# A decoder step on one core: chunk scores in four column groups, and the recurrence's outputs as 32-column products

### What is the reference?

```python
# layer 0, s5_mix: diagonal complex recurrence, then
y = einsum('gpn,btgn->btgp', c_re, hr) - einsum('gpn,btgn->btgp', c_im, hi) + d_skip * u
z = gelu(y); y_b = z * sigmoid(z @ w_glu + b_glu)
# layer 0, pool_mix: for window w in (2, 4, 8, 16)
mean = (cs[rows + 1] - cs[lo]) / cnt; y_a = ((mean - u) @ w_pool[g]) * pool_scale
h = h + concatenate([y_a, y_b]) @ w_out
# layer 1, gla_chunked, one chunk
att = einsum('bhtk,bhsk,bhtsk->bhts', qc, kc, decay)       # causal
o = einsum('bhtk,bhkv->bhtv', qc * exp(bc), S) + einsum('bhts,bhsv->bhtv', att, vc)
S = exp(blast) * S + einsum('bhsk,bhsv->bhkv', kc * exp(blast - bc), vc)
```

### What does the change do?

The state-space outputs are made as 32-column products, one per step, part and block, into the four column groups of TensorE, so that channels lie in place and GELU takes two instructions a batch; the first part of them stands ahead of the wait for the scan. The skip weights are made before the first scan, the window sums directly behind the last. The pooling products go between the third and fourth step of the gate product, and the first output projection waits for the gates one by one. The inputs of the last two batches stream their columns twice. The scores are made with queries as weights, four sub-chunks in four column groups, copied by ScalarE, turned by four transposes, and masked in one instruction. The core of the diff:

```diff
-DENSE_GLU, DENSE_POOL, DENSE_OUT, DENSE_DOWN, DENSE_IN_O, DENSE_OUT_O = 8, 12, 16, 24, 32, 56
+DENSE_POOL, DENSE_GLU, DENSE_OUT, DENSE_DOWN, DENSE_IN_O, DENSE_OUT_O = 8, 12, 16, 24, 32, 56
...
+        att_raw = nc.alloc_sbuf_tensor_at("att_raw", [P, H * CH], F32,
+                                          offset=where["ring"] + 4 * (ROLL + 2 * NSQ + 2 * NSUM))[0:QR]
...
             def outputs_gelu(b):
                 act.wait_ge(y_done, b + 1)
-                y = pairs[2][:, b % 2, 0:4 * VW].rearrange("p (j m) -> p j m", j=4)
-                for jj in range(4):
-                    to = z[32 * jj:32 * jj + 32, b, :]
-                    steps = to[:, 0:NPROMPT].rearrange("p (m o) -> p o m", o=STEP)
-                    for o in range(STEP):
-                        nc.scalar.activation(steps[:, o, :], y[32 * o:32 * o + 32, jj, NSAMP:VW], ACT.Gelu_apprx_tanh)
-                    last = nc.scalar.activation(to[:, NPROMPT:T], y[0:32, jj, 0:NSAMP], ACT.Gelu_apprx_tanh)
-                last.then_inc(z_ready, 1)
+                y = pairs[2][:, b % 2, 0:STEP * VW].rearrange("p (o m) -> p o m", o=STEP)
+                nc.scalar.activation(z[:, b, 0:NPROMPT].rearrange("p (m o) -> p o m", o=STEP), y[:, :, NSAMP:VW],
+                                     ACT.Gelu_apprx_tanh)
+                nc.scalar.activation(z[:, b, NPROMPT:T], y[:, 0, 0:NSAMP], ACT.Gelu_apprx_tanh).then_inc(z_ready, 1)
...
             copy_input_weights(3)
+            place_products()
             stack_steps(3)
-            place_products()
             copy_pool(3)
...
+            for g in range(4):
+                act.wait_ge(dense_done, DENSE_POOL + g + 1)
+                nc.scalar.activation(ycat[:, g, :], banks[g % 2][:, 0:T], ACT.Copy,
+                                     scale=vecs[:, V_PSCALE + g:V_PSCALE + g + 1]).then_inc(pool_out, 1)
...
+            def raw_scores(c):
+                act.wait_ge(att_done, 2 * c + 1)
+                nc.scalar.copy(att_raw, pairs[2][0:QR, 1, 0:H * CH]).then_inc(raw_copied, 1)
...
+                means = scr[:, 512:512 + NG * NSAMP].rearrange("p (g b) -> p g b", g=NG)
+                heads = scr[:, 576:576 + NG * 16].rearrange("p (g t) -> p g t", g=NG)
+                for g in range(NG):
+                    last = v.tensor_reduce(means[:, g], pbuf[:, g, :, 16 - (2 << g):], AX.X, ALU.add)
+                link(last)
...
-                    link(v.tensor_scalar(ycat[:, g, 0:NPROMPT], new[:, 0, 16:], 1.0 / (2 * w), None, ALU.mult))
-                    link(v.tensor_tensor(ycat[:, g, 0:16], new[:, 0, 16:32], cnt[:, g, :], ALU.mult))
-                    link(v.tensor_tensor(ycat[:, g, 0:NPROMPT], ycat[:, g, 0:NPROMPT], upad[:, g, 16:],
-                                         ALU.subtract))
-                    link(v.tensor_reduce(t4[:, 0:NSAMP], pbuf[:, g, :, 16 - 2 * w:], AX.X, ALU.add))
-                    v.scalar_tensor_tensor(ycat[:, g, NPROMPT:T], t4[:, 0:NSAMP], 1.0 / (2 * w), pbuf[:, g, :, PAST],
-                                           ALU.mult, ALU.subtract).then_inc(d_ready, 1)
+                    v.tensor_tensor(heads[:, g], new[:, 0, 16:32], cnt[:, g, :], ALU.mult)
+                    v.scalar_tensor_tensor(ycat[:, g, 16:NPROMPT], new[:, 0, 32:], 1.0 / (2 * w), upad[:, g, 32:],
+                                           ALU.mult, ALU.subtract)
+                    link(v.scalar_tensor_tensor(ycat[:, g, NPROMPT:T], means[:, g], 1.0 / (2 * w), pbuf[:, g, :, PAST],
+                                                ALU.mult, ALU.subtract))
+                    v.tensor_tensor(ycat[:, g, 0:16], heads[:, g], upad[:, g, 16:32], ALU.subtract).then_inc(d_ready, 1)
...
+            skip_weights()
             for b in range(4):
                 turn_in(b)
                 scan(b)
                 turn_back(b)
-                if b == 0:
-                    skip_weights()
-
+
+            windows()
             dve.wait_ge(h_ready, 4)
...
             def mask_scores(c):
                 if c >= 2:
                     dve.wait_ge(o_done, c - 1)
-                dve.wait_ge(att_done, c + 1)
-                for i in range(NSUB):
-                    w = SUB * (i + 1)
-                    a = pairs[2][0:w, 1, 0:H * CH].rearrange("p (h t) -> p h t", h=H)[:, :, SUB * i:w]
-                    m = bc(cst[0:w, C_MASK + SUB * i:C_MASK + w].unsqueeze(1), [w, H, SUB])
-                    v.tensor_tensor(attS[0:w, c % 2, :, SUB * i:w], a, m, ALU.mult).then_inc(att_copied, 1)
+                dve.wait_ge(att_done, 2 * c + 2)
+                a = pairs[2][0:CH, 0, 0:H * P].rearrange("p (h n t) -> p h n t", h=H, t=32)[:, :, :, 0:SUB]
+                m = bc(cst[0:CH, C_MASK:C_MASK + CH].unsqueeze(1), [CH, H, CH])
+                v.tensor_tensor(attS[:, c % 2].rearrange("p h (n t) -> p h n t", t=SUB), a,
+                                m.rearrange("p h (n t) -> p h n t", t=SUB), ALU.mult).then_inc(att_copied, 1)
...
+            dve.wait_ge(so_copied, 1)
+            v.memset(pairs[2][0:QR, 1, 0:H * CH], 0.0).then_inc(att_copied, 1)
+            keys_as_rows(0)
             mask_scores(0)
-            keys_as_rows(0)
...
-                last = mm(pairs[b % 2][:, x, jj * VW:(jj + 1) * VW], wV[:, j, x, :], uS[:, j, NSAMP:],
-                          start=True, stop=True)
+                r = 2 if b >= 2 else 1
+                last = mm(pairs[b % 2][:, x, jj * VW:(jj + r) * VW].rearrange("p (r m) -> p r m", r=r), wV[:, j, x, :],
+                          bc(uS[:, j, NSAMP:].unsqueeze(1), [P, r, VW]), start=True, stop=True)
...
-                pe.wait_ge(h_ready, b + 1)
-                for jj in range(4):
+                def step_outputs(jj, o, part):
                     j = 4 * b + jj
-                    out = pairs[2][:, b % 2, jj * VW:(jj + 1) * VW]
-                    mm(out, toep[:, j, :], uS[:, j, 0:VW], start=True, stop=False)
-                    for x in range(2):
-                        last = mm(out, cP[:, j, x].rearrange("p d c -> p (d c)"), hP[:, x, j, 0:VW],
-                                  start=False, stop=(x == 1))
+                    out = pairs[2][32 * jj:32 * jj + 32, b % 2, o * VW:(o + 1) * VW]
+                    if part == 0:
+                        return mm(out, toep[:, j, 32 * o:32 * o + 32], uS[:, j, 0:VW], start=(o == 0), stop=False)
+                    return mm(out, cP[:, j, part - 1, o, :], hP[:, part - 1, j, 0:VW], start=False,
+                              stop=(part == 2 and o == STEP - 1))
+
+                for part in range(3):
+                    if part == 1:
+                        pe.wait_ge(h_ready, b + 1)
+                    for o in range(STEP):
+                        for jj in range(4):
+                            last = step_outputs(jj, o, part)
                 last.then_inc(y_done, 1)
...
+            def pool_products():
+                pe.wait_ge(late_loaded, 4 * 16)
+                for g in range(4):
+                    pe.wait_ge(d_ready, g + 1)
+                    bank_free(DENSE_POOL + g)
+                    mm(banks[g % 2][:, 0:T], wpool[:, g, :], ycat[:, g, :], start=True, stop=True).then_inc(dense_done, 1)
+
             for k in range(4):
+                if k == 3:
+                    pool_products()
                 pe.wait_ge(z_ready, k + 1)
...
+            def gate_part(k):
+                if 3 <= k < DC - 1:
+                    pe.wait_ge(gated, k - 2)
+
             for m in range(DC):
                 if m == 0:
                     pe.wait_ge(pool_out, 4)
-                    pe.wait_ge(gated, 4)
-                dense(DENSE_OUT + m, W_OUT_E, DC * m, DC, ycat)
+                dense(DENSE_OUT + m, W_OUT_E, DC * m, DC, ycat, between=None if m else gate_part)
...
             def scores(c):
                 if c == 0:
                     pe.wait_ge(dec_ready, NSUB + 1)
+                    pe.wait_ge(att_copied, 1)
                 else:
-                    pe.wait_ge(att_copied, NSUB * c)
+                    pe.wait_ge(raw_copied, scores_at(c - 1))
                 for h in range(H):
                     for i in range(NSUB):
                         w = SUB * (i + 1)
-                        at_ = h * CH + SUB * i
-                        q = qd[:, h, c * CH + SUB * i:c * CH + w]
-                        r = min(2 * i + 2, 6)
-                        last = mm(pairs[2][0:w, 1, at_:at_ + r * SUB].rearrange("p (r t) -> p r t", r=r),
-                                  kd[i][:, h, c * w:(c + 1) * w], bc(q.unsqueeze(1), [P, r, SUB]), start=True, stop=True)
+                        first = c * CH + SUB * i
+                        last = mm(pairs[2][32 * i:32 * i + SUB, 1, h * CH:h * CH + w], qd[:, h, first:first + SUB],
+                                  kd[i][:, h, c * w:(c + 1) * w], start=True, stop=True)
+                last.then_inc(att_done, 1)
+
+            def turn_scores(c):
+                pe.wait_ge(raw_copied, scores_at(c))
+                pe.wait_ge(ktr_copied, c + 1 if c == 0 else c)
```

(37 more changed lines are left out.)

### Where does the old version spend its time?

How to read it: one execution, slowest core, us unless ns; L and a number is a source line. 1 busy time by engine, 2 the same in 40 slices (tenths; PEclk the granted TensorE clock), 3 DMA queues, 4 the chain that set the end, 5 groups by cost and what they waited for, 6 DMA issues and landing times.

```text
span 848.5 us, 12504 instructions
## 1 busy us (share of the span) xinstructions
PE 815.6 (96%) x5073; PEld 734.8 (87%) x5073; DVE 499.6 (59%) x788; ACT 444.8 (52%) x655; POOL 230.9 (27%) x88
## 2 busy tenths in 40 slices
PE   7898999999999999999989999999999999999996
PEld 5797789999999999999967878779888988988975
DVE  6999533222212111248654654677799698788985
ACT  5657625443433433565532234256667478577673
POOL 4000025776875974869600000000000000000000
PEclk9997899999999999999998999999999999999998
DMA  9519026434634635544386014288699689779701
GB/s 368 136 50 64 8 99 256 150 125 176 203 140 164 224 113 199 200 165 182 135 270 259 1 39 165 98 322 313 230 372 335 242 313 347 288 264 368 280 0 53
DMA packets 39772, 163.65 MB, mean 193 GB/s; under 512 B 12617, under 2 KB 13913, under 8 KB 32161
## 3 DMA queue, kind: packets, MB, share of 16 engines
q1 hardware_dynamic: 33488, 160.58, 52.7%
q10 hardware_dynamic: 6000, 1.57, 2.3%
q0 software_dynamic: 224, 0.67, 0.2%
HBM read 156.59 MB, written 6.22 MB: 192 GB/s over the span
## 4 chain that ended last, share of the span: by engine, by line
PE 62%; issue 12%; POOL 11%; DVE 10%; ACT 3%; DMA 1%; POOLq 0%; SPq 0%; DVEq 0%; ACTq 0%
POOL w_lo L572 11%; PE pair L1701 6%; PE pair L1669 6%; PE pair L1670 6%; PE pair L1671 6%; PE pair L2129 5%; PE pair L2124 5%; PE pair L2125 5%; DVE m_lo L1030 3%; PE pair L2170 3%; PE pair L2174 3%; PE pair L2171 3%; PE pair L2107 2%; PE pair L1963 2%; PE pair L2190 2%
## 5 line engine op out<-in xcount | busy, mean ns | idle before, releaser
L572 POOL TENSOR_TENSOR w_lo<-ring,w_hi 128x2048 fp32r<-128x2048 f32 (+1 forms) x72 | 218.7, 3061 | 113.4 <-ACT w_hi L733 113.4
L1030 DVE TENSOR_TENSOR m_lo<-ring,m_hi 128x1792 fp32r<-128x1792 f32 (+1 forms) x120 | 195.1, 1647 | 37.7 <-ACT m_hi L866 36.2
L866 ACT CAST m_hi<-ring 128x1792 fp32r<-128x1792 f32 (+1 forms) x120 | 166.0, 1396 | 75.5 <-PE pair L2129 56.1
L1669 PE MATMUL pair<-x_hi,w_hi 128*128 128x280 f32 x544 | 159.8, 294 | 0.7 <-POOL w_lo L572 0.5
L1670 PE MATMUL pair<-x_lo,w_hi 128*128 128x280 f32 x544 | 158.3, 291 | 0.0
L1671 PE MATMUL pair<-x_hi,w_lo 128*128 128x280 f32 x544 | 158.2, 291 | 0.0
L733 ACT CAST w_hi<-ring 128x2048 fp32r<-128x2048 f32 x45 | 85.8, 1907 | 62.3 <-PE pair L1671 62.3
L1669 PEld LDWEIGHTS pair<-x_hi,w_hi 128*128 128x128 f32 x544 | 102.3, 188 | 4.0 <-DVE work L1298 2.2
L1670 PEld LDWEIGHTS pair<-x_lo,w_hi 128*128 128x128 f32 x544 | 102.2, 188 | 0.1
L1671 PEld LDWEIGHTS pair<-x_hi,w_lo 128*128 128x128 f32 x544 | 102.0, 188 | 0.0
L2124 PE MATMUL pair<-m_hi,xg_hi 128*128 128x448 f32 x256 | 95.2, 372 | 0.9 <-ACT xg_lo L901 0.9
(11 more groups left out here) (368 smaller groups left out, 1344.3 us busy)
## 6 DMA issues: line engine op xcount, KB each, us to landing
ring<-in_main SPq DMA_DIRECT2D x58, 1024.0 KB, 4.9
ring<-in_up SPq DMA_DIRECT2D x64, 896.0 KB, 5.2
ring<-in_down SPq DMA_DIRECT2D x56, 512.0 KB, 4.9
work<-in_sgla SPq DMA_DIRECT2D x8, 512.0 KB, 5.1
out_glas<-work SPq DMA_DIRECT2D x8, 512.0 KB, 2.9
xT<-in_xT SPq DMA_DIRECT2D x1, 1120.0 KB, 5.4
out_yT<-xn ACTq DMA_DIRECT2D x4, 132.0 KB, 1.8
out_yT<-xn SPq DMA_DIRECT2D x4, 132.0 KB, 1.8
```

The source lines that it names most:

```text
L572: last = nc.gpsimd.tensor_tensor(w_lo[i % 3][:, t, :], ring[:, i % RAW, :].rearrange("p (t m) -> p t m", m=P)[:, t, :], w_hi[i % 3][:, t, ...
L866: nc.scalar.copy(m_hi[n % NHI][:, 0:size], ringf[:, at_:at_ + size]).then_inc(hi_ready, 1)
L1030: v.tensor_tensor(m_lo[:, at_:at_ + size], ringf[:, at_:at_ + size], m_hi[n % NHI][:, 0:size].bitcast(F32), ALU.subtract).then_inc(lo_read ...
L1669: mm(out, wh, hi, start=start, stop=False)
```

### How long did it take before?

| what | value |
|---|---|
| time, median of 3 runs | 849.91 us (848.67 to 850.63) |
| profiled execution: its time, its span | 850.39 us, 848.5 us |
| TensorE busy, share of the span | 815.6 us, 96% |
| VectorE, ScalarE, GpSimd busy | 499.6, 444.8, 230.9 us |
| granted TensorE clock, 58 to 84 us / 84 to 90 us / 90 to 97 us | 0.78 / 0.50 / 0.78 |
| granted TensorE clock, 440 to 462 us / 462 to 473 us | 0.82 / 1.00 |
| GELU pieces of 32x68 on ScalarE (L688) | 64, mean 284 ns |
| score products on TensorE (L1963), third chunk | 32 instructions, 3.69 us |

### What was expected?

VectorE's four scans were taken to pace the recurrence stage and TensorE's sequence to bound the scores. Savings of 6 to 7 us and 4 us summed to 10, 849.9 to 840; with a little kept back, 840.5 us, range 835.5 to 847.

### Faster or slower?

The kernel now needs 1.6% less time.

The changed kernel takes 836.85 us (median of 4 runs, 835.28 to 837.89) against 850.27 us (848.67 to 851.59) for the kernel before: 13.4 us less, a ratio of 0.984 with a 95% interval of 0.982 to 0.987. The profiled execution took 836.26 us with a span of 834.5 us, where the one before had 850.39 and 848.5.

A forecast was written before the change was run, and what follows sets the result against it.

The forecast's parts named there:

- Everything behind it shifts: Projections, dense and expert stages follow on TensorE and should pass on the savings; a little kept back.
- The scores' term: Layer 1 scores: 32 instructions a chunk fall from 3.7 to 2.2 us; about 1 us a chunk net, 4 over four.
- The cost of transposes and handover: Scores stage: four transposes and ScalarE's and VectorE's handover return about 0.5 us of each chunk's saving.
- The skip weights: Layer 0 scan chain: moved ahead, they should fill VectorE's wait for the first inputs, saving 2.6 us.
- The output products behind the last scan: Layer 0: 64 narrow instructions taking 3.5 to 4.5 us replace 24 matmul instructions taking 5.2 us at half clock.
- Layer 0 as a whole: Recurrence stage: skip weights, output products, GELU, pooling products and gates together save 6 to 7 us.
- The way to slower: Narrow instructions don't overlap and cost 0.11 us each; blocks run late, scores gain nothing, time 860 us; chance of slower 0.07.

The follow-up runs named there:

- the scores alone: Kernel before with only the layer 1 part: scores in four column groups, ScalarE's copy, four transposes, one mask instruction; 842.71 us against 850.72, ratio 0.990.
- layer 0 without doubling: Kernel before with the layer 0 part of the change, but each input column streamed once in all batches; 845.35 us against 850.42, ratio 0.995.
- layer 0 alone: Kernel before with only the layer 0 part of the change, doubled input columns included; 844.3 us against 850.72, ratio 0.992.
- the order alone: Kernel before with layer 0's new order only: skip weights first, window sums after last scan, pooling products earlier, gates one by one; 849.23 us, ratio 0.999.
- the doubling alone: Kernel before with only the doubled input columns of batches 2 and 3; 852.88 us against 850.42, ratio 1.004.

### Why was the prediction right, and which terms were not?

The measured outcome, 13.4 us less, has two causes. The larger is the scores: the layer 1 part alone gave 8.0 us at an unchanged mean clock (0.974). A chunk's 32 score instructions fell from 3.69 to 0.67 us and its period from 11.26 to 9.09 us, on TensorE's nearly unbroken sequence; four times 2.17 us is 8.7. The second is layer 0: its part alone gave 6.4 us, and there the mean clock rose from 0.974 to 0.983; the output projection started at 97.4 to 99.6 us instead of 102.1 to 105.6. By how the kernel before's own runs vary with their clock, I estimate that some 5 of the 6.4 us go with the clock.

The prediction was 840.5 us, 835.5 to 847. Step by step:

- "Everything behind it shifts" was right. In the profiled pair the decode products of layer 1 came 2.6 us earlier (426.40 against 428.98 us), what the projection had gained (2.5), and the span fell by 14.0 us after gains of 2.5 and 10.8 in the two stages.
- The scores' term was mis-sized, and it is why the time came out below the forecast: 4 us were forecast, 8.0 measured with that part alone. The price of an instruction was taken from the decode outputs, 0.07 us at 256 streamed columns (0.55 us is how long after the 8 the next instruction started; their line shows 0.62); with 17 to 68 columns it was 0.021 us. The cost of transposes and handover, forecast at about 0.5 us a chunk, was nearer: transposes 0.58 and a wait of 0.40 us, of which 0.85 shows in the chunk's period (3.02 saved, 2.17 left). I had also put the gain down to the four column groups. With all score products in one group they still took only 1.46 us a chunk and the kernel 837.48 us; the shape of the products, 17 queries as weights and no repeated columns, made most of it.
- The skip weights were to move out of the scan chain into a wait of VectorE ahead of the first scan, for 2.6 us. The reading was unsound: "VectorE waited until 58.0" came from a chain line of TensorE, and in that execution VectorE was busy for 7.89 of the 8 us before 58 and waited 0.17. In the profiled pair the move gained nothing, the last scan's result coming at 84.57 us and before at 84.33. Yet the wait was there in all four other traces with the skip weights inside the chain, 1.8 to 2.9 us long. Their result came at 85.9 to 87.2 us, and with the skip weights first at 84.1 to 84.6 in all six. In the mean of the traces the move was worth 1.7 us at the scan, two thirds of the forecast. That it came near was partly luck, since the row it was read from doesn't show it.
- The output products behind the last scan were mis-sized the other way: 3.5 to 4.5 us forecast for 64 instructions, 2.2 us measured at half clock (87.43 to 89.62) and 1.2 at full clock in the first batch. That gain was not kept in this execution either, since halts of 7.2 us in total, gone when the pooling states were stored in long rows, put the start of that batch at 86 to 87 us though the scan's result was there at 84.57.
- Layer 0 as a whole, forecast at 6 to 7 us, gave 6.4, but not by the sum. Only the skip weights and the output products had a price in it, 2.6 and some 1 us; GELU's, the pooling products' and the gates' share, 2 to 3 us, had none. The new order alone, earlier scan included, gave about 1 us in the times. With the narrow outputs and two GELU instructions a batch it gave some 4 more, as the mean clock rose from 0.977 to 0.982. The prediction had put the clock at nothing, so that the size of this term came out right is luck. The doubled columns alone made the kernel 2.5 us slower; beside the narrow outputs they can't be told from nothing (844.3 us with them, 845.35 without).
- The way to slower, narrow instructions at 0.11 us each, did not happen: 96 of a batch took 1.72 us at full clock (67.70 to 69.42), 0.018 each.

So the total was right to 3.7 us and its range held, with one term that was half of what came and one, layer 0, that came out by way of the clock. What stays open: why the second fall of the clock in layer 1 appears in some executions and not in others (in their profiles the kernel before, also with unrepeated query columns, the scores alone and layer 0 without doubling had it; the changed kernel, layer 0 alone, the order alone, the doubling alone and the kernel before with pooling states in long rows had not), which of the narrow outputs' effects lifts the mean clock, and why the new order's earlier scan and projection in the traces left so little in the times.

### What carries over to other kernels?

Small products are priced by the columns loaded and streamed, not by their count: before adding column groups, put the narrow operand on the weights' side and drop repeated columns, and read the price from an instruction of the same width. A wait in one engine's chain doesn't show that the next engine was idle; look at that engine's own wait before moving work into the "gap", and in more than one execution: the wait here was 0.17 us in one and 1.8 to 2.9 in four others. Where the granted clock moves between its two levels, compare mean clocks over all runs, and several executions for a milestone: a single pair of traces put the start of the projection 2.5 us earlier, where three against three put it 5.3, and a shorter stage (scores of 2.6 instead of 3.7 us) ended in a slower kernel.

### What did the hardware show that I had not expected?

- Rates of float32 matmul instructions at full clock, 128 rows deep, each with its own weight load: 0.115 us with weights of 17 to 68 columns and 34 to 102 columns streamed (3.69 us for 32); 0.082 with the same weights and 17 streamed (2.62 for 32); 0.046 with weights of 17 and 17 to 68 streamed; 0.021 for the same in four column groups; 0.018 with weights of 32 and 76 streamed in four groups.
- 4608 rows of 60 bytes kept the DMA engines full from 72 to 80 us at 15 to 24 GB/s, and from 73.6 to 86 us TensorE stood still for 7.2 us without a semaphore. In rows of 240 and 1920 bytes the same 0.28 MB were 288 packets, and the halts were 0.2 us. The Trainium skill's "DMA: Bandwidth & Descriptors", under "Specifications", wants 512 bytes or more for line rate; the trace agrees that 60 bytes are far too few, and no run tests 512. It doesn't tell of the halts.
- The clock can take back what a stage gains. TensorE was at 1.2 GHz from 72.7 to 93.2 us in layer 0 of the kernel before and from 75.8 to 89.5 in the changed one. With the query columns streamed once, it stayed there for 17 us of layer 1 instead of 6.8, and a stage whose chunks came every 10.2 us instead of 11.26 at full clock took 47.5 us as before.
